# Weight splits, a score maximum and head norms placed elsewhere in the VectorE and ScalarE streams of an attention layer

### What does this kernel compute?

```python
def attention_mixer(h, ...):
    z = h @ w_in
    c_q, c_kv, k_pe, fq, fk, fv, f_logit = jnp.split(z, ...)
    ...
    qf = rms_norm(fq.reshape(b, l, FOX_HEADS, FOX_DIM), g_q_fox)
    kf = rms_norm(fk.reshape(b, l, FOX_HEADS, FOX_DIM), g_k_fox)
    ...
    o_fox = blocked_causal_attention(pad_front(qf), pad_front(kf), pad_front(vf),
                                     FOX_DIM ** -0.5, cum_log_f)[:, PAD:]
    ...
    return jnp.concatenate([o_mla, o_fox], axis=-1) @ w_out

def sq_relu_mlp(h, w_up, w_down):
    return jnp.square(jax.nn.relu(h @ w_up)) @ w_down

# in each layer
h = h + attention_mixer(rms_norm(h, g_mix), ...)
h = h + sq_relu_mlp(rms_norm(h, g_mlp), w_up, w_down)
```

### Which lines change?

In the projection loop VectorE makes the low part of the 17th block at j = 12 inside the loop, where before it did so at n = 0 of the tile loop, and the sixth fox norm goes with it. The seventh and eighth fox norms run at n = -1 and n = 0, where before the sixth to eighth ran at n = 1, 2, 3. The maximum of tile 1 is taken at n = 0, where before it was at n = -1. At the end of the layer the splits of the first four MLP blocks (0 to 3) are spread otherwise: ScalarE makes the high parts after its residuals 1, 3, 5, 7 (before: after 1 and 4, and two at the end), and VectorE makes low parts 0, 1 and 2 ahead of `add_out` 4, 5 and 6 and low part 3 at the end (before: 0 ahead of `add_out` 4, 1 ahead of `add_out` 7, and two at the end). No operation is added or removed.

```diff
--- before.py
+++ after.py
@@ -720,10 +720,8 @@
                     head_rstd(HEADS + n - 16)
             for q in range(KB):
                 residual(1, q, HALOED, (psum_read, O["a_om"] + q + 1))
-                if q in (1, 4):
-                    split_hi(B["a_om"] + q // 4 + RING)
-            for b in (2, 3):
-                split_hi(B["a_om"] + b + RING)
+                if q % 2:
+                    split_hi(B["a_om"] + q // 2 + RING)
             mlp(0, MLP[0])
 
 
@@ -1216,8 +1214,7 @@
                     dve.wait_ge(Z["pool_set"], 10)
                     a_max(0)
                 a_read(j)
-                if j < A_LEAD - 1:
-                    split_lo(B["a_in"] + j + RING)
+                split_lo(B["a_in"] + j + RING)
                 if j == 4:
                     dve.wait_ge(psum_read, O["a_in"] + 5)
                     step(V.tensor_scalar(fgate[:, 0, :], fgate[:, 0, :], va("b_forget", 0, 0, HEADS), None, ALU.add))
@@ -1229,7 +1226,7 @@
                     V.tensor_tensor_scan(fgate[:, 3, :], fgate[:, 1, :], fgate[:, 0, :], 0.0, ALU.add, ALU.add).then_inc(Z["fg_rows"], 1)
                     dve.wait_ge(Z["fg_rows"], 1)
                     V.tensor_scalar(fgate[:, 2, :], fgate[:, 3, :], -1.0, None, ALU.mult).then_inc(Z["fg_rows"], 1)
-                if 7 <= j < A_LEAD - 1:
+                if j >= 7:
                     fox_norm(j - 7)
                 if j == 10:
                     dve.wait_ge(Z["mask_in"], 48)
@@ -1276,14 +1273,10 @@
                 v = n - 14
                 if 2 <= n <= 12 and n % 2 == 0:
                     a_read(12 + n // 2)
-                if n == -1:
-                    a_max(1)
-                elif 0 < n < N_A - 1:
+                if 0 < n + 1 < N_A:
                     a_max(n + 1)
                 if 0 <= n < N_A:
                     a_turn(n)
-                if n == 0:
-                    split_lo(B["a_in"] + A_LEAD - 1 + RING)
                 if 0 <= v < N_MLA:
                     mla_read(v)
                 if n == 11:
@@ -1295,8 +1288,8 @@
                     mul(s_kv, s_kv, t)
                 if n == 13:
                     step(mul(t, t, r_kv))
-                if n in (1, 2, 3):
-                    fox_norm(4 + n)
+                if n in (-1, 0):
+                    fox_norm(6 + n + 1)
                 if n == 5:
                     step(V.tensor_scalar(k1, k0, va("g_k_mla", 0, NOPE, QK), None, ALU.mult))
                 if n == 6:
@@ -1343,19 +1336,13 @@
                 add_out("a_om", q, n_half)
             low_part(1, 0, HALOED)
             low_part(1, 1, HALOED)
-            split_lo(B["a_om"] + RING)
-            add_out("a_om", 4, n_half)
-            low_part(1, 2, HALOED)
-            low_part(1, 3, HALOED)
-            for q in (5, 6):
+            for q in range(4, KB):
+                split_lo(B["a_om"] + q - 4 + RING) if q < 7 else None
                 add_out("a_om", q, n_half)
-                low_part(1, q - 1, HALOED)
-            split_lo(B["a_om"] + 1 + RING)
-            add_out("a_om", 7, n_half)
-            for q in (6, 7):
+                low_part(1, q - 2, HALOED)
+            for q in (KB - 2, KB - 1):
                 low_part(1, q, HALOED)
-            for b in (2, 3):
-                split_lo(B["a_om"] + b + RING)
+            split_lo(B["a_om"] + 3 + RING)
             mlp(0, HALOED)
```

### What does the profiler show before the change?

The page is one execution under the profiler, slowest core; times in us unless marked ns, Lnnn a source line. Parts: engine busy times, 40 slices in busy tenths (PEclk is TensorE's granted clock), DMA queues, the critical chain, the costliest instruction groups (busy, mean ns, idle before and its releaser), DMA issues.

```text
span 1247.9 us, 24156 instructions
## 1 busy us (share of the span) xinstructions
PE 1219.5 (98%) x8266; PEld 1115.0 (89%) x8266; DVE 902.6 (72%) x1556; ACT 714.8 (57%) x1301; POOL 257.3 (21%) x269
## 2 busy tenths in 40 slices
PE   6999999999999999999999999999999999999996
PEld 5998889999999988888889988888889998888885
DVE  5788876555557988875678878886658878777564
ACT  4656756664444556664447876664446687665441
POOL 3000022220010114430120003441004602443010
PEclk9999999999999999999999999999999999999998
DMA  6513326655557556656565436565556444665540
GB/s 221 158 35 131 103 71 200 200 170 192 179 186 226 179 172 199 199 172 200 170 204 172 162 98 202 179 199 169 197 152 192 136 136 152 193 194 183 188 135 34
DMA packets 202388, 207.19 MB, mean 166 GB/s; under 512 B 6079, under 2 KB 199605, under 8 KB 202185
## 3 DMA queue, kind: packets, MB, share of 16 engines
q1 hardware_dynamic: 200053, 203.12, 50.9%
q10 hardware_dynamic: 2260, 3.09, 0.8%
HBM read 205.12 MB, written 2.63 MB: 166 GB/s over the span
## 4 chain that ended last, share of the span: by engine, by line
PE 89%; DVE 6%; ACT 2%; issue 2%; DMA 1%; SPq 0%; DVEq 0%; ACTq 0%; POOLq 0%; POOL 0%
PE PS L1813 32%; PE PS L1814 16%; PE PS L1807 11%; PE PS L1808 10%; PE PS L1809 10%; DVE wlo L1018 1%; PE PS L2048 1%; PE PS L2026 1%; DMA raw<-in_w_in_attn 1%; PE PS L1983 1%; PE PS L2142 1%; PE PS L2140 1%; PE PS L2141 1%; DVE x L995 1%; ACT whi L514 0%
## 5 line engine op out<-in xcount | busy, mean ns | idle before, releaser
L1018 DVE TENSOR_TENSOR wlo<-raw,whi 128x1024 fp32r<-128x1024 f32 x370 | 454.0, 1235 | 165.8 <-ACT whi L514 163.8
L514 ACT ACTIVATE whi<-raw 128x1024 fp32r<-128x1024 f32 x370 | 388.7, 1054 | 317.6 <-PE PS L1814 212.3
L1813 PE MATMUL PS<-x,whi 128*128 128x512 f32 x832 | 291.5, 395 | 0.0
L1813 PE MATMUL PS<-hid,whi 128*128 128x512 f32 x768 | 268.0, 396 | 0.2
L1807 PE MATMUL PS<-x,whi 128*128 128x258 f32 (+2 forms) x864 | 250.1, 289 | 3.0 <-DVE x L995 2.0
L1808 PE MATMUL PS<-x,whi 128*128 128x258 f32 (+2 forms) x864 | 246.6, 285 | 0.0
L1809 PE MATMUL PS<-x,wlo 128*128 128x258 f32 (+2 forms) x864 | 245.4, 284 | 0.0
L1814 PE MATMUL PS<-x,wlo 128*128 128x256 f32 x832 | 234.7, 282 | 0.0
L1814 PE MATMUL PS<-hid,wlo 128*128 128x256 f32 x768 | 213.6, 278 | 0.0
L1695 POOL TENSOR_TENSOR acc<-acc,sq 128x256 f32<-128x256 f32 (+2 forms) x72 | 59.3, 824 | 675.4 <-ACT sq L552 339.0
L1813 PEld LDWEIGHTS PS<-x,whi 128*128 128x128 f32 x832 | 156.4, 188 | 35.9 <-DVE x L995 0.3
(11 more groups left out here) (301 smaller groups left out, 1718.8 us busy)
## 6 DMA issues: line engine op xcount, KB each, us to landing
raw<-in_mlp_w SPq DMA_DIRECT2D x64, 1024.0 KB, 5.4
raw<-in_w_mlp_up SPq DMA_DIRECT2D x32, 1024.0 KB, 5.5
raw<-in_w_mlp_down SPq DMA_DIRECT2D x32, 1024.0 KB, 5.1
raw<-in_w_in_conv SPq DMA_DIRECT2D x12, 1024.0 KB, 5.2
raw<-in_attn_w_in SPq DMA_DIRECT2D x12, 1024.0 KB, 5.2
raw<-in_mlstm_w_in SPq DMA_DIRECT2D x12, 1024.0 KB, 5.3
raw<-in_w_in_attn SPq DMA_DIRECT2D x9, 1024.0 KB, 5.6
raw<-in_w_out_attn SPq DMA_DIRECT2D x4, 1024.0 KB, 5.2
```

The costliest lines, as they stand in the source:

```text
L514: A(part_view(whi, b), raw_view(b), ACT.Copy).then_inc(w_hi, 1)
L1018: V.tensor_tensor(part_view(wlo, b), raw_view(b), f32(part_view(whi, b)), ALU.subtract).then_inc(w_lo, 1)
L1813: mm(dst.rearrange("p (a t) -> p a t", a=2), std_cols(whi[b % RING], k), xs_both, start=first, stop=False)
```

### How fast was the old version?

| | |
|---|---|
| median of 3 runs | 1249.7 us (1249.5 to 1249.9) |
| profiled execution | 1249.7 us, span 1247.9 us |
| PE busy | 1219.5 us, 98% |
| DVE busy | 902.6 us, 72% |
| ACT busy | 714.8 us, 57% |
| mean granted TensorE clock | 0.996 |
| `wlo` on DVE (L1018) | 370 operations, 1235 ns each |
| `whi` on ACT (L514) | 370 operations, 1054 ns each |

### Faster or slower?

New time over old: 1.0058, so slower.

The changed kernel takes 1256.2 us (median of 4 runs, 1254.3 to 1259.2) beside 1249.6 us before (1249.2 to 1249.9): slower by 6.6 us, ratio 1.0058 with a 95% interval of 1.0044 to 1.0073. The profiled execution took 1256.4 us with a span of 1254.6 us, 6.7 us over that of before; the mean granted TensorE clock was 0.993 (before 0.996).

A forecast was written before the change was run, and what follows sets the result against it. TensorE (PE), 98% busy, was taken as the bound; 2.2 us at the first joint (2.4 less 0.2) plus 2.3 at the second made 4.5 us, carried to the end: 1254.2 us, range 1251.8 to 1256.2.

The forecast's parts named there:

- The first wait: Where projections pass into the attention loop: the later maximum of tile 1 makes TensorE stall some 2.4 us.
- The give-back of 0.2 us: After the first joint's stall: fox norms no longer standing behind the maximum of tile 1 may give back 0.2 us.
- The second wait: Where attention passes into the MLP: a third low part and its high-part wait delay the seventh x block some 2.3 us.
- The prediction's way to a smaller loss: Attention loop absorbs most of the first stall, tail costs about 1.5 us: about 1251.5 us, within 0.2% (same: 0.09).

### Why was the prediction wrong in size, and right on the cause?

The kernel became slower by 6.6 us (1249.6 to 1256.2 us, ratio 1.0058, 1.0044 to 1.0073). The main cause is the order of VectorE's stream at two joints: the first where the projections pass into the loop over attention tiles, the second where the attention layer passes into its MLP. In each, VectorE work that nobody needed soon (low parts of weight blocks, and head norms at the first) was put ahead of an operation that TensorE was waiting for. This makes 2.7 us of wait at the first joint and 2.4 us at the second, 5.1 us together; with both waits filled by useless matmuls, so that only they are left, the kernel was 5.2 us slower than before (ratio 1.0042, 1.0026 to 1.0059). The rest is put down to TensorE's clock, which fell to its lower level after the engine had stood idle: in the two profiled executions the waits make 5.1 us, the clock behind the second joint 2.1, and small differences elsewhere -0.5, together the 6.7 us between their spans. This share rests on traces; the interval with the waits filled and that of the changed kernel overlap.

- **That both joints cost, and that the cost is carried to the end, was right.** The prediction had two waits on TensorE and added them: 2.2 and 2.3 us, 1254.2 us in all, with a range up to 1256.2. With the attention part put back alone the kernel was 3.0 us above the one before (ratio 1.0024, 1.0013 to 1.0035), and with the end of the layer put back alone 2.9 us above (1.0023, 1.0014 to 1.0033). From the first read of an MLP block to the last norm the profiled executions of both kernels need the same 1045.1 us.
- **The first wait was put at 2.4 us and is 2.73.** The reason held: the low part (1.22 us, behind 1.03 us of waiting for its high part) and two fox norms (1.03 us each from start to start, where the prediction took 0.96) stood ahead of the maximum of the next attention tile, which began at 67.77 us where 67.95 was forecast, although the stage began 0.3 us earlier. Counted from the projection's read the chain was about 0.1 us longer than forecast, and from the maximum to the transpose it took 1.00 us and not 0.85. The chain is a group and not one operation. From the scores of tile 2 to the transpose of tile 1 TensorE needed 3.19 us, beside 0.46 before. With only the maximum moved ahead it still waited for the copy of the previous tile and needed 2.46; with only the low part moved back it was 0.93 us, as the norms then ran while VectorE would have waited for ScalarE.
- **The give-back of 0.2 us was not there.** The prediction took it off the first wait, as the norms no longer stand in the attention loop. From the transpose to the end of the attention loop, two executions without any slow stretch took 107.95 us (norms in their old places) and 108.00 us (norms ahead).
- **The second wait was put at 2.3 us and is 2.37.** The prediction said that a third low part of the weights would stand ahead of the seventh of the eight x blocks that the MLP reads, with a wait for its high part. That block reached TensorE 12.80 us after the first of the final `add_out` operations, where before it took 10.43. The third low part (1.23 us) and VectorE's 1.28 us of waiting for a high part that ScalarE began only at 186.38 us, behind the scaling of the sixth block (q = 5), were named and sized rightly. With this one operation moved behind the x blocks the kernel was as fast, within the intervals, as with the whole end put back (ratio 1.0017, 1.0008 to 1.0027, and 1.0023 over the kernel before).
- **The step that failed is a term that the sum did not have: TensorE's clock.** The prediction took an idle microsecond to cost a microsecond. After the wait of 2.61 us before the fifth x block the granted clock was 0.50, the level of 1.2 GHz, and 26 matmuls ran between 189.5 and 195.5 us where 52 had run. With the same chain on VectorE and the wait filled with 24 useless matmuls the clock stayed at 1.00 and the joint took 16.45 us instead of 18.56: 2.1 us of clock. So this joint costs 4.5 us in the profiled execution, nearly twice its wait. The size varies: with the attention part put back the joint took 17.20 us, 3.1 over the kernel before, and that kernel was 3.0 us (1.6 to 4.4) slower than before. The 1254.2 us of the prediction have no such term, and the measured median, 1256.22 us, lies just above the 1256.2 that its range ended at. The two waits alone, 5.1 instead of 4.5 us, would have made 1254.8.
- **The first gap had its slow stretch too, and in the profiled executions it added nothing.** The kernel before falls to half clock at 97.3 us, behind short waits that its attention loop has anyway; the changed kernel falls at about 69.6 us instead. With one such stretch the loop takes 109.5 to 109.6 us in either, without one 108.0. But the one need not stand in for the other: with the third low part moved behind the x blocks, one execution had both falls and its loop took 112.4 us. So the clock may cost at the first joint as well in some executions; how often was not measured.
- **The prediction's way to a smaller loss did not come.** It had the attention loop take up most of the first wait, and the second low part fall from 1.76 us as it no longer ran beside GpSimd. The loop took up none of the wait (109.52 us beside 109.63), and the low part still ran beside GpSimd and took 1.64 us.

VectorE worked in program order here, and the chain rests on it: the scores of tile 1 were issued at 63.35 us, and their maximum began at 67.77, although VectorE stood idle for 1.03 us before the low part at 64.56. The Trainium skill, Perfetto Trace Analysis, section Tensor Engine Instruction (MATMUL, LD_WEIGHTS), says that VectorE and ScalarE are strict FIFO; for VectorE this trace agrees.

Of the clock the rows show this much: the matmuls behind the 2.61 us gap start 0.22 us apart at a granted clock of 0.50 and 0.12 us apart at 1.00. The Trainium skill, TensorE: Matmul & The Clock Gate, section What's actually happening, has a monitor set the clock to one of two levels, 1.2 and 2.4 GHz, by how busy the engine has been of late, and calls the monitor's window free-running, so that the same kernel shows a different number of slow matmuls from run to run. That fits what the executions show: the attention loop's own waits (0.62 and 0.69 us in the kernel before) were followed by a fall in the kernel before and not in the changed one, came without one in the executions whose loop took 107.95 and 108.00 us, and were followed by one in the execution of 112.4 us, though the clock had fallen there at the first gap already. Why a given gap is followed by a fall and the next is not was not tried and stays open.

### What carries over to other kernels?

In a stream that runs in program order, an early piece of work costs its time plus its own wait for inputs, and it costs this to whatever stands behind it; before moving a weight split or a norm forward, ask which operation behind it the busiest engine waits for, and when the work moved is really needed. Price a new wait on TensorE twice: once as a wait, and once for the clock that may fall behind it, here 0.75 to 2.1 us for a gap of 2.6. And look whether a shorter wait nearby is already followed by such a fall: in the profiled executions of the two kernels the two did not add, in one other execution both came.

### What was not expected of the hardware?

Behind a gap of 2.61 us in a stream of otherwise dense matmuls the clock was at half level from 189.5 to 195.5 us; behind one of 2.57 us at the first joint it fell about 0.8 us after the work had begun again (matmuls 0.12 us apart until 69.55 us, then 0.23). Where only the maximum of tile 1 was moved ahead, that gap was 1.84 us and the clock behind it stayed at 1.00 from 69 to 73 us. How long the slow stretch lasts differs: behind the same 2.61 us gap it cost 2.1 us in the changed kernel and 0.75 us with the attention part put back (17.20 against 16.45 us). Useless matmuls in the gaps kept the clock at 1.00 from 66 to 73 us and from 186 to 195.5. One fall costs the attention loop about 1.6 us (109.5 instead of 107.95), and two cost 4.4 in the one execution that had both (112.36). As a fall comes in some executions and not in others, it is likely to be a part of the scatter of the times; how large a part was not measured. Of eleven executions of the changed kernel the one with the lowest mean clock, 0.990, took 1259.3 us, and the three at 0.993 took 1254.3 to 1256.4.
